# Decoder step on one core: FFN with sums of x among the plain pairs, rotating PSUM banks, parts of 6, 8 and 8 blocks, and an earlier mean-square matmul

## What was changed

Five edits, and nothing else:

1. The sums of x are formed in other places: `token_sum` steps 0 to 4 and `token_lo` 0 to 3 replace `token_sums`. Steps 0 and 1 stand in plain pair 0, steps 2 and 3 in pair 1, step 4 in pair 2, and the three `tl` in pairs 2, 2 and 3. In pair 0 the `wl` of the next weight chunk stands ahead of the gate. ACT casts the sums at the end of pair 1 in place of the start of pair 2. TensorE waits for each `tl` where that product begins, not for three of them ahead of the first product.
2. `bank_set` rotates a, b through the bank pairs (0, 1), (4, 5), (2, 3), and c between the banks 6 and 7 (bank 2 for pair 4). The waits of the first three pairs of a group ask for the copies of single down tiles in place of all 8.
3. `down_tile` gives down tiles to bank pairs in the order in which the last pairs of a group free them; ACT seeds two tiles ahead of the last silu, and two behind it.
4. Groups of 6, 8 and 8 pairs in place of 8, 7 and 7.
5. `x_mean_square` stands ahead of block 4 in place of block 6 of the fourth tile, in every stage. The embedding tiles use bank pairs in the order 2, 3, 1.

```diff
-DOWN_BLOCKS = (8, 7, 7)
+DOWN_BLOCKS = (6, 8, 8)
...
+        def bank_set(f):
+            q = f - PLAIN
+            i = (0, 4, 2)[q % 3]
+            return i, i + 1, 2 if q == 0 else 6 + q % 2
+
+        def down_tile(g, d):
+            x = (0, 2, 1)[(FIRST[g + 1] - 1 - PLAIN) % 3]
+            y = {0: 2, 2: 1, 1: 0}[x]
+            return (y, {0: 2, 2: 1, 1: 0}[y], 3, x)[d % 4]
...
                 for k in range(KT):
-                    if k == 6:
+                    if k == 4:
                         x_mean_square(L, hq)
...
                 if f == PLAIN:
                     pe.wait_ge(gate_ready.sem, gate_ready.at(L, n + f - 1))
                     pe.wait_ge(h_ready.sem, h_ready.at(L, n + f - 1))
-                    pe.wait_ge(tl_ready.sem, tl_ready.at(L, 4 * s + 3))
...
-                elif f < FIRST[g] + 2:
-                    pe.wait_ge(yp_ready.sem, yp_ready.at(L, (2 * s + g) * KT))
+                elif f < FIRST[g] + 3:
+                    pe.wait_ge(yp_ready.sem, yp_ready.at(L, (2 * s + g - 1) * KT + (5, 7, 8)[f - FIRST[g]]))
...
                 product(a, G, 1, xh[:, 0:4, 0], xl[:, 0:4, 0], True, False).then_inc(pr_done.sem, 1)
+                if f == PLAIN:
+                    pe.wait_ge(tl_ready.sem, tl_ready.at(L, 4 * s + 1))
+                elif f == PLAIN + 1:
+                    pe.wait_ge(h_ready.sem, h_ready.at(L, n + f - 1))
+                elif f == FIRST[g]:
+                    pe.wait_ge(yp_ready.sem, yp_ready.at(L, (2 * s + g - 1) * KT + 7))
+                else:
+                    pe.wait_ge(cs_ready.sem, cs_ready.at(L, 2 * (k - 1)))
                 product(c, G, 0, th[:, 2], tl[:, 2], True, False).then_inc(used.sem, 1)
...
+                if f == PLAIN:
+                    pe.wait_ge(tl_ready.sem, tl_ready.at(L, 4 * s + 2))
                 product(a, G + 1, 0, th[:, 1], tl[:, 1], False, False).then_inc(pr_done.sem, 1)
...
+            def up_plain(L, s, f):
+                G = L * X_ALL + up_at(s, f)
+                if f == 0:
+                    weight_lo(G + 4)
+                    gate(L, s, f, T(plain_at(f, 0)))
+                    weight_lo(G + 5)
+                    h_plain(L, s, f, 0)
+                    token_sum(L, s, 0)
+                    h_lo(L, s, f, 0)
+                    token_sum(L, s, 1)
```

More of the change, by code:

```diff
@@ L1322, in seed @@
             def seed(L, s, g, d):
-                act.activation(T(d % 4), y_ff[:, d], ACT.Copy).then_inc(seeded.sem, 1)
+                act.activation(T(down_tile(g, d)), y_ff[:, d], ACT.Copy).then_inc(seeded.sem, 1)
             def token_hi(L, s, n, dst, src, at):
@@ L1386, in up @@
                 if g:
-                    act.wait_ge(cs_ready.sem, cs_ready.at(L, 2 * (s * FAST + last - PLAIN) + 2))
-                    for d in range(1, 4):
-                        seed(L, s, g, d)
+                    act.wait_ge(cs_ready.sem, cs_ready.at(L, 2 * (s * FAST + last - PLAIN) + 1))
+                    seed(L, s, g, 2)
+                    seed(L, s, g, 3)
                 h_hi(L, s, last, g)
@@ L1396, in down_part @@
                     act.wait_ge(used.sem, G + 1)
-                    act.activation(y_ff[:, d], T(d % 4), ACT.Copy).then_inc(yp_ready.sem, 1)
+                    act.activation(y_ff[:, d], T(down_tile(g, d)), ACT.Copy).then_inc(yp_ready.sem, 1)
                     if g and d < 4:
@@ L1869, in token_sums @@
                                                       ALU.mult, ALU.add)
-                    done(ins)
-                elif step == 1:
-                    ve.wait_ge(tf_ready.sem, tf_ready.at(L, 5 * s + 2))
+                elif step == 2:
                     for k in range(4):
@@ L1882, in token_sums @@
                                                       ALU.mult, ALU.subtract)
[L1883 to L1889 removed]
+                ins.then_inc(tf_ready.sem, 1)
@@ L1893, in token_sums @@
                       .then_inc(tl_ready.sem, 1)
+            def up_plain(L, s, f):
[8 more added lines that the diff above has]
+                    token_sum(L, s, 1)
+                elif f == 1:
+                    gate(L, s, f, T(plain_at(f, 0)))
+                    weight_lo(G + 4)
+                    h_plain(L, s, f, 0)
+                    token_sum(L, s, 2)
+                    h_lo(L, s, f, 0)
+                    token_sum(L, s, 3)
+                    weight_lo(G + 5)
+                elif f == 2:
+                    gate(L, s, f, T(plain_at(f, 0)))
+                    weight_sums(L, s, PLAIN)
+                    weight_lo(G + 4)
+                    token_lo(L, s, 0)
+                    token_sum(L, s, 4)
+                    h_plain(L, s, f, 0)
+                    token_lo(L, s, 1)
+                    h_lo(L, s, f, 0)
+                    weight_lo(G + 5)
+                else:
+                    gate(L, s, f, T(plain_at(f, 0)))
+                    weight_lo(G + 4)
+                    token_lo(L, s, 2)
+                    h_plain(L, s, f, 0)
+                    weight_lo(G + 5)
+                    h_lo(L, s, f, 0)
```

127 lines of the change are left out of this document (50 added, 77 removed).

## The program it belongs to

```python
D_MODEL, D_FF, DEPTH = 1024, 2816, 2

def _swiglu(x, wg, wu, wd):
    return (jax.nn.silu(x @ wg) * (x @ wu)) @ wd

def _layer(x, pe, w, cache):
    f1 = _swiglu(_rms(x, w['g_f1_pre']), w['w_f1_gate'], w['w_f1_up'], w['w_f1_down'])
    x = x + 0.5 * _rms(f1, w['g_f1_post'])
    ymix, st = _token_mixing(_rms(x, w['g_mix_pre']), w, cache)
    x = x + _rms(ymix, w['g_mix_post'])
    f2 = _swiglu(_rms(x, w['g_f2_pre']), w['w_f2_gate'], w['w_f2_up'], w['w_f2_down'])
    x = x + 0.5 * _rms(f2, w['g_f2_post'])
    gate = jax.nn.sigmoid(_rms(x, w['g_ple_pre']) @ w['w_ple_gate'])
    x = x + _rms(gate * (pe.astype(x.dtype) @ w['w_ple_proj']), w['g_ple_post'])
```

## The kernel as it stood

| | before |
|---|---|
| median of 3 runs | 2420.68 us (2418.98 to 2424.27) |
| profiled execution: time | 2419.02 us |
| its span, first to last instruction | 2417.1 us |
| TensorE (PE) busy | 2287.2 us, 95% of the span |
| VectorE (DVE) busy | 1565.8 us, 65% |
| ScalarE (ACT) busy | 1140.7 us, 47% |
| mean granted TensorE clock | 0.971 of full |

### One profiled run, no edit

The page is one execution under the profiler, slowest core; times in us unless marked ns, Lnnn a source line. Parts: engine busy times, 40 slices in busy tenths (PEclk is TensorE's granted clock), DMA queues, the critical chain, the costliest instruction groups (busy, mean ns, idle before and its releaser), DMA issues.

```text
span 2417.1 us, 42972 instructions
## 1 busy us (share of the span) xinstructions
PE 2287.2 (95%) x18074; PEld 2192.4 (91%) x18074; DVE 1565.8 (65%) x2543; ACT 1140.7 (47%) x1917; POOL 9.3 (0%) x18
## 2 busy tenths in 40 slices
PE   7999999999899999999999999999998999999997
PEld 6999999998678999999889999999985789999996
DVE  5838486664548838485687475766655488484856
ACT  4536464341345536465555354644314455364653
POOL 0000000000000000000000000000000000000000
PEclk9999999999899999999999999999998999999998
DMA  4223232221552222232223232322216423232321
GB/s 157 88 79 102 92 103 78 88 85 37 220 220 76 95 93 94 91 101 93 80 75 106 71 108 85 97 71 89 76 55 268 180 79 105 71 108 86 115 71 55
DMA packets 74527, 244.14 MB, mean 101 GB/s; under 512 B 14424, under 2 KB 16736, under 8 KB 74336
## 3 DMA queue, kind: packets, MB, share of 16 engines
q1 hardware_dynamic: 74336, 241.39, 30.2%
HBM read 234.48 MB, written 6.88 MB: 100 GB/s over the span
## 4 chain that ended last, share of the span: by engine, by line
PE 82%; DVE 9%; ACT 6%; issue 2%; DMA 1%; SPq 0%; DVEq 0%; ACTq 0%
PE psum L667 33%; PE psum L694 31%; PE psum L684 7%; PE psum L1016 2%; DVE wl L1765 2%; DMA rq<-in_weights 1%; PE psum L1079 1%; ACT wh L1278 1%; DVE x L1814 1%; PE psum L1113 1%; PE psum L1051 1%; ACT th L1328 1%; PE psum L884 0%; PE psum L1027 0%; PE psum L871 0%
## 5 line engine op out<-in xcount | busy, mean ns | idle before, releaser
L1765 DVE TENSOR_TENSOR wl<-rq,wh 128x1024 fp32r<-128x1024 f32 (+3 forms) x508 | 559.8, 1111 | 364.5 <-ACT wh L1278 230.5
L694 PE MATMUL psum<-xh,wh 128*128 128x272 f32 x1152 | 334.4, 290 | 25.4 <-DVE tl L1888 19.7
L694 PE MATMUL psum<-xh,wl 128*128 128x272 f32 x1152 | 335.6, 291 | 0.0
L694 PE MATMUL psum<-xl,wh 128*128 128x272 f32 x1152 | 334.3, 290 | 0.0
L1273 ACT CAST wh<-rq 128x1024 fp32r<-128x1024 f32 (+1 forms) x288 | 266.3, 941 | 132.5 <-PE psum L694 95.0
L1278 ACT CAST wh<-rq 128x1024 fp32r<-128x1024 f32 (+3 forms) x220 | 215.2, 980 | 207.0 <-DMA rq<-in_weights 83.7
L667 PE MATMUL psum<-xh,wh 128*128 128x272 f32 x1168 | 252.7, 298 | 12.8 <-DVE wl L1765 8.5
L667 PE MATMUL psum<-hh,wh 128*128 128x272 f32 x1240 | 257.5, 289 | 0.4
L667 PE MATMUL psum<-hl,wh 128*128 128x272 f32 x1240 | 256.0, 288 | 0.0
L667 PE MATMUL psum<-hh,wl 128*128 128x272 f32 x1240 | 255.3, 287 | 0.0
L694 PE MATMUL psum<-th,wl 128*128 128x272 f32 x864 | 251.3, 291 | 0.0
(11 more groups left out here) (297 smaller groups left out, 4349.4 us busy)
## 6 DMA issues: line engine op xcount, KB each, us to landing
rq<-in_weights SPq DMA_DIRECT2D x276, 512.0 KB, 3.5
rq<-in_weights SPq DMA_DIRECT2D x64, 448.0 KB, 3.3
kv<-in_kc SPq DMA_DIRECT2D x32, 672.0 KB, 8.2
kv<-in_vc SPq DMA_DIRECT2D x32, 672.0 KB, 6.6
rq<-in_weights SPq DMA_DIRECT2D x16, 320.0 KB, 4.0
rq<-in_weights SPq DMA_DIRECT2D x8, 384.0 KB, 4.7
x<-in_x SPq DMA_DIRECT2D x4, 544.0 KB, 6.8
out_x<-x SPq DMA_DIRECT2D x8, 272.0 KB, 2.1
```

What stands on the lines that cost most here:

```text
L694: ins = pe.matmul(psum[:, bank, 0:HALF], w, r, start=first and b == 0 and n == 0, stop=last and b == 3 and n == 2, skip_group_check=True)
L1765: ve.tensor_tensor(dst, whole, top.bitcast(F32), ALU.subtract).then_inc(lo.sem, 1)
```

## Timing with the edit

Run time went down by 1.6%.

The changed kernel takes 2382.63 us (median of 4 runs, 2379.89 to 2386.08) against 2420.73 us for the kernel before, run beside it: ratio 0.9842, 95% interval 0.9824 to 0.9859. A second set (`after_again`) gave 2383.96 against 2417.77 us (0.9854, 0.9840 to 0.9867). That is 34 to 38 us faster; 36.0 were forecast. The profiled execution took 2379.89 us with a span of 2377.8 and a mean granted clock of 0.978 (before 0.971).

A forecast was written before the change was run, and what follows sets the result against it. TensorE, busy 2287 of 2417 us, was taken as the bound, leaving at most 130 us of gaps. Terms: 25.2 - 3.4 + 7.8 - 1.2 + 3.0 + 4.6 = 36.0 us, giving 2384.5 us, range 2376 to 2398.

The forecast's parts named there:

- Start of an FFN: Mean square to pair 4's third product: moved sums and earlier mean square gain 6.3 us per FFN, 25.2 in all.
- Part 1: Start of each FFN, four times: DVE's chain never idles and starts 1.5 us earlier, gaining 25.2 us.
- What is late next: Pair 4's third product: a stop of about 2.4 us is left, for ACT's bank copy behind the `hh` cast.
- The clock behind that stop: Behind pair 4's remaining stop: low clock in two FFNs of four, about 1.7 us each, -3.4 us.
- Banks and copies: Between a group's last down tile and the next pair: 0.97 us of TensorE loss goes, 8 times, 7.8 us.
- Groups of 6, 8, 8: Waiting for `hl` at the first down tile costs 1.2 us; more work behind y's mean square gains 3.0.
- my 6.2: Pair 4's third product to y's first mean square: 7.8 - 3.4 - 1.2 + 3.0 = 6.2 us gained.
- Earlier mean square elsewhere: Mixing and embedding stages: stops for `z`, `act_out` and one `wl` shrink or go, gaining 4.6 us.
- Mixing stages: Both mixing stages from the recurrent gate on: forecast gain 0.
- Twice as long behind every stop: Rival: low clock behind every stop left, twice as long, 2394.9 us; chance 0.17 shared with a half-shortened chain.
- Sums that do not shorten the chain: Rival at FFN starts: third product stays where it was, 14.2 us gained, 2406.5 us; chance 0.09, halfway within 0.17.
- Longer pairs: Rival: fast pairs lengthen; from 0.53 us each the gain is gone, at 0.7 the time is 2432; chance of slower 0.04.

The follow-up runs named there:

- after_again: The changed kernel timed again unaltered, beside the kernel before: 2383.96 us, ratio 0.9854.
- sums_old: Changed kernel with the sums of x in their old places on DVE and ACT and the wait for three `tl` ahead of pair 4: 2400.24 us, ratio 0.9924.
- stat6: Changed kernel with the mean square of x ahead of block 6 again in every stage: 2393.88 us, ratio 0.9897.
- copy_first: Changed kernel with ACT's bank copy at pair 4 ahead of the `hh` cast of pair 3: 2375.66 us, ratio 0.9824.
- all8: Changed kernel with the first three pairs of a group waiting for all eight copies to `y_ff`, banks still rotating: 2388.35 us, ratio 0.9877.
- parts877: Changed kernel with groups of 8, 7, 7 as before: 2382.12 us, ratio 0.9852.
- before_stat4: Kernel before with only the mean square of x moved from block 6 to ahead of block 4: 2411.07 us, ratio 0.9969.
- before_again: The kernel before run once more unaltered for a second profile: 2418.53 us, ratio 1.0.
- early_sums: Changed kernel with sum steps 0 and 1 ahead of DVE's wait for `r2`: 2371.23 us, ratio 0.9806.
- seed_first: early_sums with ACT's seed for a group's first down tile ahead of its cast of the last weight chunk: 2366.24 us, ratio 0.9781.

## Review

### Why the prediction was right, point by point

- *Start of an FFN* (forecast 25.2, measured 27.2). Each step came where it was put: the gate's tile at 43.84 (43.83 forecast), DVE's last step at 71.52 (71.59), pair 4 at 68.00 (67.97), third product at 73.30 (73.4), stop 2.11 (2.4). `sums_old` shows that Part 1 carries it, `stat6` that 1.5 us of each is the earlier mean square. Of the 2 us above the forecast one is 0.25 in each FFN (the first gained 38.89 - 33.85 + 1.51 = 6.55, not 6.3); the other is that I took the first FFN for all four, and the others took 0.2 to 0.5 us longer before. The second profile of before has 38.5 to 39.7 at that place, so that much is within what one execution differs from the next.
- *What is late next.* ACT's bank copy behind the `hh` cast, as forecast, although the profile names a `wl`: `copy_first` gained 2.27 us there (2.4 forecast), though 1.85 of them were lost again further on. The Trainium skill, "TensorE: Matmul & The Clock Gate", section "Architectural detail: the array is 16x 32x32, not 1x 128x128", says that ACT works strictly in order. The trace agrees: in the changed kernel ACT is idle for 1.79 us ahead of the cast, while the product to be copied was made by about 69.7 (68.00 + 11 x 0.1257 + 0.29).
- *The clock behind that stop* (forecast two falls in four of 1.7 us). It fell in one of four, and 8 times in 19 over five profiles, at 1.52 us. The count is right as a chance. The size was put too high: 13 to 15 matmuls of 0.1 are 1.3 to 1.5 and not 1.7.
- *Banks and copies* (7.8). `all8`: 1.94 us in an FFN, 7.8 in four.
- *Groups of 6, 8, 8* (-1.2 and +3.0). The rows have 0.33 x 4 for `hl` and 0.7 x 4 for the cover. Not in my sum: seeds later by 0.1 each, 0.8 in all. The net is under 1 us and not 1.8, and `parts877` is level with it. With these sizes the table's second line should be 7.8 - 1.5 - 1.3 - 0.8 + 3.0 = 7.2, where 3.0 is the work moved behind the mean square; 6.1 were measured, and 1.1 stays unassigned, so that the agreement with my 6.2 is partly luck.
- *Earlier mean square elsewhere* (forecast 4.6, table 0.7). The gain itself is as forecast where the clock falls as often: 0.8 ahead of each recurrent gate (`before_stat4`), and 1.5 in each embedding stage (73.40 and 75.22 us in `all8` and `copy_first`, which have no fall there, against 74.87 and 76.68 before). What the step left out is the clock. In the profiled pair it fell in both embedding stages of the changed kernel and in neither before, which took back 1.6 in each, 3.2 in all. Over the eight profiles of the changed kernel and its variants with the earlier mean square it fell in 11 of 16 embedding stages, in the two of before in 1 of 4. I had counted falls at one stop only.
- *Mixing stages* (0). The pair of profiles differs by 6.7 us, but the second profiles of the same two kernels by 0.4, so nothing of it is the change's. The two sets of times, 33.8 and 38.1 us apart, lie on both sides of the 36.0. That the whole is within 2 us of the forecast is partly luck: the FFNs' starts gave 2.0 more and the stage starts 3.9 less.
- *Small slips in the working.* 79.76 - 73.4 is 6.36 and not 6.3, 4 x 0.8 is 3.2 and not 3.3, and 2420.7 - 36.0 is 2384.7 and not 2384.5. None matters to the sum.
- *Rivals.* Twice as long behind every stop: no. Sums that do not shorten the chain: no (`sums_old`; in DVE's timeline the idle times are gone). Longer pairs: no, in the changed kernel's profile the ordinary pairs repeat at 10.56 us, as before.

### What to carry to other kernels

When a chain on one engine waits again and again for a second engine, put a piece of work that waits for nothing into each of those waits (here 4.4 us of idle time in each FFN went). Put ahead of the chain, into idle time that is there anyway, such work is worth more still (DVE's 13 us: another 9 to 12 us of the whole). Check a named releaser against what the waiting instruction needs and when each of these ended: here the profile named `wl`, and the cause was a copy queued behind a cast. Then follow what the moved piece delays: of 2.27 us gained at the copy 1.85 were lost again two and four products on. Before giving a difference between two profiles to a change, look whether untouched stages differ by as much.

### What the runs showed of the hardware that was not expected

The clock's fall does not follow from the length of the stop. The same stop of 1.99 us, ahead of the mean square of y at the end of the second FFN, is followed by a granted clock of 0.57 in the changed kernel and of 1.00 in `all8`, and the kernel before has a longer stop of 2.72 at that place and keeps 1.00. First the changed kernel, stop and window:

```profile
1122.81 0.91 PE L709 MATMUL psum<-acc,con 128*128 128x272 f32 x2 [1.99 <-DVE acc L1797]
```

```profile
1122.70:1126.70 4.00, 3.89 (x15) 3.51 (x16) 3.58 (x9) 2.87 (x6) 0.00 (x0) 0.57 0.07 9
```

Then `all8`:

```profile
1126.71 0.73 PE L709 MATMUL psum<-acc,con 128*128 128x272 f32 x2 [1.99 <-DVE acc L1797]
```

```profile
1126.60:1130.60 4.00, 3.89 (x27) 3.74 (x28) 3.58 (x9) 3.97 (x9) 0.00 (x0) 1.00 0.06 7
```

And the kernel before:

```profile
1141.97 0.73 PE L701 MATMUL psum<-acc,con 128*128 128x272 f32 x2 [2.72 <-DVE acc L1793]
```

```profile
1141.87:1145.87 4.00, 3.90 (x27) 3.75 (x28) 3.58 (x9) 3.97 (x9) 0.00 (x0) 1.00 0.08 10
```

The second execution of the same kernel, `before_again`, has the same stop there, and behind it the lower clock:

```profile
1140.10 0.73 PE L701 MATMUL psum<-acc,con 128*128 128x272 f32 x2 [2.72 <-DVE acc L1793]
```

```profile
1140.00:1144.00 4.00, 3.90 (x17) 3.70 (x18) 3.58 (x9) 2.86 (x6) 0.00 (x0) 0.63 0.05 7
```

The Trainium skill, "TensorE: Matmul & The Clock Gate", section "HAM oscillation — how this bites in real kernels", ties the fall to longer stops than these; here it came behind stops of 2 us in some executions and not in others. What decides between them stays open. For a sum over stops, this case gives an estimated cost of 8/19 x 1.52 = 0.6 us for each stop of 2.1 us, and removing the stop altogether (`early_sums`, `seed_first`) gave no fall behind pair 4 in 8 FFNs.
